# The final norm of a first block and the first pre-norm of a second one, from two sums taken side by side, with one root between them

### What is the reference?

```python
def rms_norm(x, g):
    y = xf * lax.rsqrt(jnp.mean(xf * xf, axis=-1, keepdims=True) + EPS)   # EPS = 1e-6
    return (y * g.astype(jnp.float32)).astype(x.dtype)
...
    return rms_norm(x_lat, g_final)                 # end of first_block
...
    for layer in range(DEPTH):                      # second_block
        h = rms_norm_2(x, ln_mix_pre[layer])
        if layer % 2 == 0:
            m = even_mixer(h, ev_w_in[e], ...)      # z = h @ w_in, then pool mixer, gated mixer, w_out
        ...
        x = x + rms_norm_2(m, ln_mix_post[layer])   # x itself is still needed here
```

### Which lines change?

The root of the pre-norm is no longer taken from the normed x. With s1 the sum of x² and s2 the sum of (g_final·x)², the pre-norm of the final norm is x · g_final · mix_pre · (s2/D + EPS·(s1/D + EPS))^(-1/2). So ScalarE squares each finished chunk of x twice, plain and scaled by `g_final`; GpSimd and TensorE form both sums (banks 6 and 7); VectorE puts s1·EPS + D·EPS² beside s2 (`dve_both`), ScalarE takes the logarithm and the exponential of that (`act_both`), and the pre-norm of the first mixer reads X1 with the product of the two gains. The final norm's own root follows on ScalarE (`act_last`), and `dve_final` moves behind the pre-norm. The squares of X2 for `mix_0` and their eight ones-matmuls go away. ScalarE waits for `dve_final` before it evicts the first product of the mixer, as the target lies over X1, and the constants of the mixer are loaded after the last `w_down` product instead of after `dve_final`.

```diff
@@ squares, twice in the last layer
+        def act_square_summed(site, s, c, n, w, which, view, **more):
...
             for i, s in enumerate(mine(l)):
                 pe_square_summed(("x2", l), s, DC, s[1] - s[0], i)
+                if l == DEPTH - 1:
+                    pe_square_summed("final", s, DC, s[1] - s[0], 1)
@@ act_ffn
                     act_square_summed(("x2", l), s, m, DC, s[1] - s[0], j, X[:, m, s[0]:s[1]])
+                    if l == DEPTH - 1:
+                        act_square_summed("final", s, m, DC, s[1] - s[0], 1, X[:, m, s[0]:s[1]], scale=vx("g_final", m))
@@ pool_ffn
                 pool_square_summed(("x2", l), s, m, DC, s[1] - s[0], mine(l).index(s))
+                if l == DEPTH - 1:
+                    pool_square_summed("final", s, m, DC, s[1] - s[0], 1)
@@ new
+        def dve_both():
+            dve.wait_ge(product, "square", ("x2", 1), LAT, DC - 1)
+            dve.e.tensor_scalar(GLU[:, 1, :], banks.at(("x2", 1), LAT), EPS, D * EPS * EPS, ALU.mult, ALU.add).then_inc(
+                *conv_part("both"))
+            dve.wait_ge(product, "square", "final", LAT, DC - 1)
+            dve.wait_ge(conv_part, "both")
+            dve.e.tensor_tensor(rstd[:, 1, :], GLU[:, 1, :], banks.at("final", LAT), ALU.add).then_inc(
+                *banks.back(("final", LAT), conv, "both"))
+            dve.e.tensor_tensor(both_gain, vx("g_final", 0, DC), vec2[:, 0, C2["mix_pre"][0]:C2["mix_pre"][0] + DC],
+                                ALU.mult).then_inc(*modded("both"))
+            dve.wait_ge(modded, "both")
+
+        def act_both():
+            act.wait_ge(conv, "both")
+            act.e.activation(rstd[:, 1, :], rstd[:, 1, :], ACT.Ln, scale=1.0 / D).then_inc(*logged("both"))
+            act.wait_ge(logged, "both")
+            act.e.activation(rstd[:, 1, :], rstd[:, 1, :], ACT.Exp, scale=-0.5).then_inc(*rooted("mix_0", ALL))
+
+        def act_last(l):
+            act.wait_ge(product, "square", ("x2", l), LAT, DC - 1)
+            act.wait_ge(conv_part, "both")
+            act.e.activation(rstd[:, 0, :], banks.at(("x2", l), LAT), ACT.Ln, bias=eps_col, scale=1.0 / D).then_inc(
+                *banks.back((("x2", l), LAT), logged, ("x2", l), LAT))
+            act_both()
+            act_root(("x2", l), LAT, T2, 0)
@@ dve_pre_norm
+            y_of = first_y if site == "mix_0" else pre_y
...
+                    if site == "mix_0":
+                        x, gain_c, r = X1[:, c, LAT[0]:LAT[1]], both_gain[:, c:c + 1], rstd[:, 1, :]
@@ sp_even
-            sp.wait_ge(normed, "final", 7)
+            sp.wait_ge(conv, "down", 1, 1, DC - 1, LAT)
@@ act_even
                 act_prepare()
+                act.wait_ge(normed, "final", DC - 1)
@@ vector_program
-            dve_final(1)
             errand("even")
+            dve_both()
             for l in range(DEPTH):
                 dve_pre_norm(f"mix_{l}", l, "mix_pre")
+                if l == 0:
+                    dve_final(1)
                 (dve_even, dve_odd)[l](f"mix_{l}")
@@ tensor_program
-                pe_x_squares(f"mix_{l}")
+                if l:
+                    pe_x_squares(f"mix_{l}")
@@ scalar_program
-                act_roots("x2", l)
+                if l < DEPTH - 1:
+                    act_roots("x2", l)
+            act_last(1)
             for l in range(DEPTH):
-                act_x_squares(f"mix_{l}", lambda c: (added, ("ffn", 0), c) if l else (normed, "final", c))
+                if l:
+                    act_x_squares(f"mix_{l}", lambda c: (added, ("ffn", 0), c))
                 act_pre_norm(f"mix_{l}")
```

More of the change, by code:

```diff
@@ L529, in build @@
         silu_c = common(DC, 2)
-        eps_col = common(1)
+        eps_col, both_gain, both_eps = common(1), common(DC), common(1)
         wide_at = common.at
@@ L673, in mm3_side, with act_square @@
             return last
-        def act_square(site, s, c, view):
+        def act_square(site, s, c, view, **more):
             row = rows.take(act, site, s, c)[:, 0:view.shape[-1]]
-            act.e.activation(row, view, ACT.Square).then_inc(*squared(site, s, c))
+            act.e.activation(row, view, ACT.Square, **more).then_inc(*squared(site, s, c))
         def pe_square(site, s, c, n, w, which):
@@ L687, in pe_square @@
                 *rows.back((site, s, c), product, "square", site, s, c))
-        def act_square_summed(site, s, c, n, w, which, view):
+        def act_square_summed(site, s, c, n, w, which, view, **more):
             if c == 0:
-                act.e.activation(rstd[:, which, 0:w], view, ACT.Square).then_inc(*squared(site, s, c))
+                act.e.activation(rstd[:, which, 0:w], view, ACT.Square, **more).then_inc(*squared(site, s, c))
             else:
-                act_square(site, s, c, view)
+                act_square(site, s, c, view, **more)
         def pool_square_summed(site, s, c, n, w, which):
@@ L1877, in build @@
         rot_lay = Layout(arena, hid_at + 2 * HALF_FC * T2 + 2 * T2, mixer_end)
+        first_y = buffers("first_pre", [GLU[:, i, :] for i in range(2)])
         posf = rot_lay(T2)
@@ L1927, in dve_pre_norm @@
                 if c < DC:
-                    y = pre_y.take(dve, site, c)
-                    dve.e.scalar_tensor_tensor(out=y, in0=X2[:, c, :], scalar=v2(l, gname, c), in1=rstd[:, 0, :],
-                                               op0=ALU.mult, op1=ALU.mult).then_inc(*scaled(site, c))
+                    y = y_of.take(dve, site, c)
+                    x, gain_c, r = X2[:, c, :], v2(l, gname, c), rstd[:, 0, :]
+                    if site == "mix_0":
+                        x, gain_c, r = X1[:, c, LAT[0]:LAT[1]], both_gain[:, c:c + 1], rstd[:, 1, :]
+                    dve.e.scalar_tensor_tensor(out=y, in0=x, scalar=gain_c, in1=r, op0=ALU.mult, op1=ALU.mult).then_inc(
+                        *scaled(site, c))
                 if c:
@@ L1933, in dve_pre_norm @@
                     dve.wait_ge(h_hi, site, c - 1)
-                    dve.e.tensor_tensor(lo, pre_y.at(site, c - 1), hi.bitcast(F32), ALU.subtract).then_inc(
-                        *pre_y.back((site, c - 1), h_lo, site, c - 1))
+                    dve.e.tensor_tensor(lo, y_of.at(site, c - 1), hi.bitcast(F32), ALU.subtract).then_inc(
+                        *y_of.back((site, c - 1), h_lo, site, c - 1))
         def act_pre_norm(site):
+            y_of = first_y if site == "mix_0" else pre_y
             for c in range(DC):
                 act.wait_ge(scaled, site, c)
-                act.e.activation(h2_part(c, *ALL)[0], pre_y.at(site, c), ACT.Copy).then_inc(*h_hi(site, c))
+                act.e.activation(h2_part(c, *ALL)[0], y_of.at(site, c), ACT.Copy).then_inc(*h_hi(site, c))
         def pre_gates(site):
```

### What did one profiled run look like?

How to read it: one execution, slowest core, us unless ns; L and a number is a source line. 1 busy time by engine, 2 the same in 40 slices (tenths; PEclk the granted TensorE clock), 3 DMA queues, 4 the chain that set the end, 5 groups by cost and what they waited for, 6 DMA issues and landing times.

```text
span 3796.4 us, 42577 instructions
## 1 busy us (share of the span) xinstructions
PE 3462.3 (91%) x17750; PEld 2888.4 (76%) x17750; DVE 1884.8 (50%) x2667; ACT 1441.0 (38%) x2201; POOL 310.4 (8%) x244
## 2 busy tenths in 40 slices
PE   7898898999999988898789999879999988879997
PEld 6778777888888876777667888757887776758886
DVE  5674555747635345655565544544343555243233
ACT  4553453233323335434424333433222345353222
POOL 0000001211001100000011001120000200230002
PEclk9999999999999999999999999989999889989999
DMA  5111114523321121011453332212222201112221
GB/s 201 34 33 48 53 45 164 174 77 128 113 82 67 53 73 44 29 48 56 135 209 110 109 108 84 94 67 81 95 100 94 73 31 34 45 45 97 98 93 68
DMA packets 74495, 321.96 MB, mean 85 GB/s; under 512 B 8896, under 2 KB 17856, under 8 KB 52288
## 3 DMA queue, kind: packets, MB, share of 16 engines
q1 hardware_dynamic: 74304, 319.25, 24.3%
HBM read 303.49 MB, written 15.73 MB: 84 GB/s over the span
## 4 chain that ended last, share of the span: by engine, by line
PE 49%; DVE 5%; ACT 4%; DMA 2%; POOL 2%; issue 1%; POOLq 0%; ACTq 0%; DVEq 0%; SPq 0%
PE psum L657 13%; PE psum L658 13%; PE psum L659 13%; POOL arena L1954 1%; PE psum L1157 1%; DVE split_weights L628 1%; DMA arena<-w_ada_dram 1%; PE psum L670 1%; ACT split_weights L617 1%; PE psum L671 1%; PE psum L672 1%; PE psum L1169 1%; DVE arena L1447 0%; PE psum L2685 0%; PE psum L2661 0%
## 5 line engine op out<-in xcount | busy, mean ns | idle before, releaser
L657 PE MATMUL psum<-split_inputs,split_weights 128*128 128x512 f32 (+1 forms) x2872 | 1055.4, 367 | 17.9 <-DVE split_weights L628 13.8
L658 PE MATMUL psum<-split_inputs,split_weights 128*128 128x512 f32 (+1 forms) x2872 | 1047.5, 365 | 0.0
L659 PE MATMUL psum<-split_inputs,split_weights 128*128 128x512 f32 (+1 forms) x2872 | 1046.5, 364 | 0.0
L628 DVE TENSOR_TENSOR split_weights<-arena,split_weights 128x2048 fp32r<-128x2048 f32 (+3 forms) x246 | 505.2, 2054 | 413.9 <-ACT split_weights L617 413.6
L657 PEld LDWEIGHTS psum<-split_inputs,split_weights 128*128 128x128 f32 x2872 | 546.2, 190 | 110.6 <-DVE split_weights L628 16.2
L658 PEld LDWEIGHTS psum<-split_inputs,split_weights 128*128 128x128 f32 x2872 | 545.7, 190 | 86.6 <-issue 2.5
L659 PEld LDWEIGHTS psum<-split_inputs,split_weights 128*128 128x128 f32 x2872 | 544.8, 190 | 86.4
L617 ACT ACTIVATE split_weights<-arena 128x2048 fp32r<-128x2048 f32 (+3 forms) x246 | 413.9, 1683 | 176.9 <-PE psum L659 152.2
L657 PE MATMUL psum<-split_hidden,split_weights 128*128 128x512 f32 (+1 forms) x880 | 324.1, 368 | 1.0 <-DVE split_weights L628 0.9
L658 PE MATMUL psum<-split_hidden,split_weights 128*128 128x512 f32 (+1 forms) x880 | 323.9, 368 | 0.0
L659 PE MATMUL psum<-split_hidden,split_weights 128*128 128x512 f32 (+1 forms) x880 | 323.7, 368 | 0.0
(11 more groups left out here) (327 smaller groups left out, 5025.3 us busy)
## 6 DMA issues: line engine op xcount, KB each, us to landing
arena<-w_up_dram SPq DMA_DIRECT2D x44, 1024.0 KB, 4.8
arena<-ffn_up_dram SPq DMA_DIRECT2D x44, 1024.0 KB, 4.8
arena<-w_ada_dram SPq DMA_DIRECT2D x80, 512.0 KB, 3.8
arena<-w_in_dram SPq DMA_DIRECT2D x32, 1024.0 KB, 4.9
arena<-w_down_dram SPq DMA_DIRECT2D x32, 704.0 KB, 4.0
arena<-ffn_down_dram SPq DMA_DIRECT2D x32, 704.0 KB, 4.1
arena<-od_w_in_dram SPq DMA_DIRECT2D x13, 1024.0 KB, 4.8
arena<-w_ada_dram SPq DMA_DIRECT2D x8, 1024.0 KB, 12.8
```

The source lines that it names most:

```text
L628: dve.e.tensor_tensor(ws[:, i, 1, 0:nk * w], raw_view(key), ws[:, i, 0, 0:nk * w].bitcast(F32), ALU.subtract).then_inc(*w_lo(*key))
L657: pe.e.matmul(dst, a[0], b[0], start=i == 0, stop=False)
L658: pe.e.matmul(dst, a[0], b[1], start=False, stop=False)
L659: ins = pe.e.matmul(dst, a[1], b[0], start=False, stop=i == n - 1)
```

### How long did it take before?

| | |
|---|---|
| median of 3 runs | 3796.89 us |
| the profiled execution's own time | 3798.26 us |
| its span | 3796.4 us |
| PE busy | 3462.3 us (91%) |
| DVE busy | 1884.8 us (50%) |
| ACT busy | 1441.0 us (38%) |
| POOL busy | 310.4 us (8%) |
| mean granted TensorE clock | 0.955 of full speed |
| PE waits at L686 for ACT's squares (L679), whole span | 31.1 us, 15 times |
| PE waits at L670 for the low parts of the pre-norm (L1934), whole span | 20.4 us, 4 times |

### Faster or slower?

Change in run time: -0.15%.

The changed kernel takes 3792.33 us (median of 20 runs, 3787.07 to 3797.60). Beside them the kernel before took 3798.62 us (median of 20, 3795.41 to 3803.56). The ratio is 0.9985 with a 95% interval of 0.9979 to 0.9991: 6.3 us or 0.15% faster, surely faster, and within 0.2%. The time lies 1.1 us above the forecast range.

What follows compares the result with a forecast made beforehand. At the seam, two roots and VectorE's scaling set the time while TensorE only adds squares. Gain 12.3 - 3.3 = 9.0 us, less 0.7 for the clock, some 8.3 us: 3788.4 us, range 3785.6 to 3791.2.

Steps and rivals of the forecast that it cites:

- 0.7 us for the clock: At TensorE's new wait: clock may fall to its lower level, costing another 2 us, at about one chance in three.
- What the seam saves: From first sum to mixer: one root, eight squares with ones-matmuls and the final norm leave the path; pre-norm starts 12.3 us sooner.
- What the order on VectorE gives back: Final norm (5.4 us) runs before the second weight block's split (2.3 us), so TensorE waits 3.3 us; net gain 9.0 us.
- Behind this, the order is as before and the gain should stay: After the second weight block starts: order unchanged, so the net gain of 9.0 us should stay.
- The way to slower: Added squares and GpSimd's adds delay `w_down` splits beyond slack, 2 us each, costing 16 us, ending at 3804; slower: chance 0.04.

### Why the gain was smaller than forecast

The forecast was 3788.4 us, and its sum a gain of 8.3 us (the stated time lies 8.5 us under the 3796.89 us that three runs had given; 0.2 of that no term explains). The change gained 6.3 us and took 3792.33 us. The main cause of what is missing is that the new wait of TensorE cost more than its own length: the clock fell behind it and the gain did not stay whole, where the forecast had taken 0.7 us for the clock and nothing for the rest. Point by point:

- **What the seam saves: right.** The forecast said that the pre-norm starts 12.3 us sooner, by 1.7 us for the second sum, 0.75 for the add, and 2.70 from there to the scaling. Measured were 1.7, 0.69 and 2.91 us, and the first matmul of the mixer came 9.59 us behind the start of the first sum instead of 21.72, 12.1 us sooner. The 0.2 us too much in the last term is the logarithm of the final norm's own root, which ScalarE takes first and which still held it when the input of the other logarithm was ready.
- **What the order on VectorE gives back: right.** The forecast put the final norm's 5.4 us ahead of the split of the second weight block and called for a wait of 3.3 us on TensorE. Two executions showed 2.36 and 3.42 us. The second weight block started 26.13 us behind the first sum instead of 35.13: 9.0 us sooner, as forecast. With this one split moved ahead of the final norm the wait was gone, and the kernel took 3787.22 us.
- **"Behind this, the order is as before and the gain should stay": this step failed, and with it the 0.7 us for the clock, the term of the sum that was too small.** The gain at the seam is 9.0 us and that of the whole kernel 6.3, so 2.7 us went behind it (3.3 us when the same kernel was timed again). The part that the traces show is the granted clock right behind the wait. The forecast had seen that it might fall, but gave it one chance in three. It fell in three of the four profiled executions with that wait: waits of 3.27, 3.42 and 3.47 us were followed by 7 us at a mean clock of 0.75, which cost 1.6 us, and a wait of 2.36 us by none. The row of the kernel before that the forecast leaned on (the clock at 0.92 in the mean over an idle stretch of 4 us) shows one fall, late in one wait; it says nothing on how often a wait somewhat shorter escapes. The Trainium skill, "TensorE: Matmul & The Clock Gate", section "Part 1: The HAM clock gate", says that the activity window is free-running and does not begin anew with a kernel, so that a transition comes sooner or later against the work. These traces agree: the first fall of the clock lay at 47.98 us in the profile before, at 47.95 in the changed kernel's first one, and at 45.81 in its second one. The Trainium skill, on the same page, section "HAM oscillation — how this bites in real kernels", has waits for data making the matmuls behind them run cold, as the stretches at 0.75 do.
- **That the wait is the main cause of the shortfall is shown by taking it away.** Without the wait the second weight block starts 2.4 us sooner, yet the median went from 3792.33 to 3787.22 us, 5.1 us lower. When everything was then put 2.4 us later, still without the wait, it was 3788.25 us (3783.76 to 3790.70), beside 3791.81 us (3789.40 to 3797.13) for the changed kernel on the same chip. There the second block started only 1.14 us sooner than in the changed kernel, and the other 2.4 us of the 3.6 are what follows from the wait. Over all that was timed, the four sets of runs with the wait (the change twice, and with two delays ahead of its pre-norm) lost 2.7 to 3.6 us between the seam and the end, by their medians, and the three without it (the split first, without and with a delay, and the kernel before with a delay) -0.1 to 1.5 us, so the wait costs some 2.4 us beyond its length. With 2.4 in place of 0.7 the forecast's own sum gives a gain of 6.6 us; 6.3 were measured.
- **How it costs that much: shown for a part.** The clock right behind the wait took 1.6 us in three executions of four, 1.2 us in the mean. The other 1 us or so is open. In the traces TensorE was busy 1243.9 to 1248.5 us behind the seam in the forms with the wait and 1240.6 to 1242.5 us in those without, for the same matmuls, so more of them ran at the lower level, later on too; what makes that follow from the wait was not found. Nor does every loss need the wait: the delayed form without it took 1373.4 us behind the seam in its trace, 3.1 us more than the kernel before.
- **The odd mixer: open.** In two of eight profiled executions this stage took 318.5 and 317.5 us instead of 313.4 to 314.6, at a lower clock (0.87 and 0.88 against 0.89). Both were of kernels with the wait, 600 us ahead of it, but two others with the wait did not have it, and neither delay turned it on or off in a regular way. It looks like chance in where waits fall against the clock; it was not forced by any run, and eight executions don't tell whether the change makes it more frequent.
- **The base.** Three runs had put the kernel before at 3796.89 us, twenty at 3798.62. By itself that lifts the forecast by 1.7 us of the 3.9 us by which it missed, to 3790.1 us, and the other 2.2 us are the smaller gain. The 1.7 us were bad luck in three draws and no step of the reasoning.
- **The way to slower did not show.** The forecast had named the added squares in the last `w_down` blocks as the danger. They did hold up VectorE's last four weight splits there, which waited 2.58 us for ScalarE instead of 1.97 and took 2.2 us instead of 1.6, but TensorE had the slack: the changed kernel stood 0.45 us behind the kernel before a hundred us ahead of the first sum, and 0.46 us at its start.

### What carries over to other kernels?

When a change shortens the path into a stage, look at what else must be ready soon after: here a block of weights had 1 us of slack, and an operation moved ahead of it on VectorE gave back a quarter of the gain. Put the moved work behind the preparation that feeds the bottleneck; that alone was worth 5 us, nearly as much as the 6.3 us of the whole change. And price a new wait of TensorE of a few us above its length: here waits of 2.4 to 3.5 us cost some 2.4 us more than that, as the matmuls behind them may run at half speed.

### What was not expected of the hardware?

How long the first weight block takes depends on where the fall of the clock lies against it. The changed kernel started this block, 96 matmuls, 9.59 and 9.60 us behind the start of the first sum in two executions, and it took 14.17 us at a mean granted clock of 0.81 in one and 13.11 us at 0.88 in the other. So a later start can cost less than the delay: with the second block split first, 2.4 us more ahead of the first block moved the second by 1.24 us, as the first took 14.32 us undelayed and 13.20 us delayed, when part of the low clock passed while nothing ran. These are two executions; the medians, 3787.22 and 3788.25 us on two chips, agree but are too scattered to show it.

A table load of ScalarE did not hide under a wait as it had before. In the kernel before it ran while ScalarE waited for the sum:

```profile
2390.91 1.28 ACT L715 ACT_TABLE_LOAD   x1
2392.99 0.69 ACT L715 ACTIVATE arena<-psum,arena 128x512 f32<-128x512 f32 x1 [0.79 <-PE psum L710]
```

In the changed kernel this logarithm waits for VectorE's first operation as well, and the load came only behind that:

```profile
2394.21 1.28 ACT L1938 ACT_TABLE_LOAD   x1 [2.25 <-DVE arena L1919]
2395.50 0.69 ACT L1938 ACTIVATE arena<-psum,arena 128x512 f32<-128x512 f32 x1
2396.09 0.62 ACT L1931 ACTIVATE arena<-arena 128x512 f32<-128x512 f32 x1
```

The input of the logarithm at L1931 was ready at 2395.85, so this cost 0.24 us here.
